# The first two weight tiles of a dense stage, run together by k-tile instead of one after the other

## The chip, the core and the metric

One core of one Trainium2 chip runs the whole program. The time is that of the device, in microseconds, median of the runs. Engines: TensorE (PE in the profile, with PEld for its weight loads), VectorE (DVE), ScalarE (ACT), GpSimd (POOL), and SyncE (SP), which here only issues DMAs.

## The reference

Two layers of a hybrid decoder over a prompt of 1024 tokens and 8 sample tokens that share the weights; model width 1024, everything float32. Each layer is x = x + mixer(rmsnorm(x)), then x = x + ffn(rmsnorm(x)).

```python
# layer 0, mixer: Conformer convolution module
a = h @ w_pw1 + b_pw1
glu = a[..., :D_MODEL] * sigmoid(a[..., D_MODEL:])
c = silu(layernorm(causal_dwconv(glu, w_dw, b_dw)))      # 31 taps
out = c @ w_pw2 + b_pw2
# layer 1, mixer: attention over a window of 128 with sinks, 16 heads, 4 KV heads
qkv = h @ w_qkv;  q, k = rope(q), rope(k)
out = softmax_with_sink(q k^T) v @ w_o
# both layers: gated MLP, D_FF = 2816
g, u = h @ w_in
out = (silu(causal_dwconv(g, w_dw, b_dw)) * u) @ w_down  # 3 taps
```

The outputs are the normed y of both groups and the new convolution, key, value and FFN states.

## The kernel before

**Layout.** Activations lie transposed: channels on the 128 partitions, the 1032 tokens (T) in the free dimension, eight k-tiles of 128 channels (KT). A product in float32 is made of three matmul passes (`PASSES`): each operand is split into a high half in a rounded format and a low half, the rest; the passes are high x high, high x low and low x high. A weight tile is 1024 x 128. For one k-tile it takes 3 passes times 3 column chunks of 344, so 9 matmuls, and 72 for the tile. `dense(side, slot)` (L1389) does one tile: `side` is the PSUM bank group (0 to 2 or 3 to 5), `slot` one of two slots of W. Before it, it waits for the weight tile (`s_w`) and, in `begin_group` (L1383), until the group before the last one has been taken out of PSUM (`s_pr`). With `wait_h` it waits for each k-tile of the activations (`s_h`).

**Weights.** SyncE loads raw tiles into two RAW slots, each load waiting for the split that last read its slot (`load`, L342, and `wo`, L409). GpSimd splits them in `split` (L443): a cast to the high half (L450) and a subtract for the low half (L452), written to the same slot of W. Before it writes, it waits until the matmuls of the tile ahead have started (`s_wstart`, signalled by the first matmul of every `dense` and `down`), since then the slot that it writes is free. So the split of tile n+1 starts when tile n starts on TensorE. `stretch` (L455) is the loop over pairs of splits, in the order in which TensorE uses the tiles.

**Stages.** First pointwise product with the convolution, layer norm, second pointwise product (L1526), first FFN (`ffn`, L1532), QKV (L1561), attention (`attention_pe`), output projection (L1576), second FFN. Every stage but the first begins with two tiles, `dense(0, 0, wait_h=True)` and `dense(1, 1)`. Where an RMS norm stands ahead, the product is made of x times the norm's gain, and the token scale is applied later, when the result is taken out of PSUM. The scale comes out of three hooks that TensorE runs between k-tiles, in banks 6 and 7: `token_sums` (L1424, 18 matmuls of one column over the squares that VectorE has added), `broadcast` (L1433) and `broadcast_samples` (L1441). They stand after k-tile 2 of the first tile and after 1 and 4 of the second.

**Between stages.** VectorE takes the last tile out of PSUM and adds it to x (`x_add`, L688: L693, or L695 with a bias) and at once makes the low halves of the next stage's H (`split_lo`, L653: L657 or, with a gain, L659; in the layer norm's case L854), after ScalarE has made the high half (L1061, L1066, L1132). After the first two halves it adds the last squares (`add_square`, L662, at L666), then it makes the other six. In the layer norm GpSimd multiplies the upper four tiles by the scale (L485) and then splits the second tile of the stage; in attention it scales the probabilities (L491) and then splits the projection's first tile.

Of the kernel before, what the change touches and what calls it, by code (L numbers as in the profile page):

```python
# [1 line left out]

# [11 lines left out]
P = 128  # L30
D = 1024
KT = D // P
# [3 lines left out]
NCH = 3  # L36
CH = T // NCH
# [3 lines left out]
FT = F // P  # L41
# [6 lines left out]
HD = 64  # L48
GROUP = 4
NH = 16  # L50
NKV = 4
# [87 lines left out]
def build(nc, a):  # L139
    ctx = ExitStack()  # L140
    with ctx:
# [8 lines left out]
        W = sb("W", [P, 2, 2, D], F32R)  # L150
# [35 lines left out]
        with ExitStack() as s:  # L186
            H = sb("H", [P, 2, KT, T], F32R, s)
# [8 lines left out]
        PS = ctx.enter_context(nc.psum_tensor("PS", [P, 8, BANK], F32))  # L196
# [39 lines left out]
        s_raw = [sem("raw_loaded0"), sem("raw_loaded1")]  # L236
        s_hi = sem("weight_hi")
        s_go = sem("split_may_start")
        s_w = sem("weight_ready")
        s_wstart = sem("weight_started")  # L240
        s_tr = sem("transposed")
        s_trr = sem("transpose_taken")
        s_mm = sem("dense_done")
# [4 lines left out]
        s_h = sem("h_ready")  # L248
# [80 lines left out]

        UNITS = [(n, p, hf) for n in range(NB) for p in range(2) for hf in range(2)]  # L330
        HEADS, KV_READY = 2 + 2 * KT, 5
        ROW_DMAS = 20
        STORES = 23
        block = ctx.enter_context(nc.Block())
# [103 lines left out]
        @block.gpsimd  # L438
        def _(pool):
            started, ready, hi = Count(), Count(), Count()  # L440
            raw = [Count(), Count()]

            def split(slot, per, free):  # L443
                pool.wait_ge(s_raw[slot], raw[slot].next(per))
                if free:
                    pool.wait_ge(s_wstart, started.at())
                started.n += 1

                pool.sem_inc(s_go, 1)
                nc.gpsimd.tensor_copy(W[:, slot, 0, :], RAW[:, slot, :]).then_inc(s_hi, hi.up())  # L450
                pool.wait_ge(s_hi, hi.at())
                nc.gpsimd.tensor_tensor(W[:, slot, 1, :], RAW[:, slot, :],  # L452
                                                  W[:, slot, 0, :].bitcast(F32), ALU.subtract).then_inc(s_w, ready.up())

            def stretch(count, per=32):  # L455
                with turns(pool, 0, count // 2, {started: 2, ready: 2, hi: 2, raw[0]: per, raw[1]: per}):
                    split(0, per, True)
                    split(1, per, True)

            split(0, 32, False)  # L460
            split(1, 32, True)
            n_ffn = 3 * FT
            tt, cg = Count(), Count()

            def add_conv(i):

                pool.wait_ge(s_tt, tt.next())
                if tt.n > 1:
                    pool.wait_ge(s_cs, tt.at(1))
                nc.gpsimd.tensor_tensor(ACC, ACC, tile(CONV, i), ALU.add).then_inc(s_cs, 1)  # L470
            split(0, 32, True)
            split(1, 32, True)
            split(0, 32, True)
            split(1, 32, True)
            add_conv(0)
            with turns(pool, 3, KT, {started: 2, ready: 2, hi: 2, raw[0]: 32, raw[1]: 32, tt: 1}) as i:
                split(0, 32, True)
                split(1, 32, True)
                add_conv(i - 2)
            split(0, 32, True)  # L480
            add_conv(KT - 2)
            add_conv(KT - 1)
            pool.wait_ge(s_rs, 1)
            for m in range(KT // 2, KT):
                nc.gpsimd.tensor_tensor(CONV[:, m, :], CONV[:, m, :], RS, ALU.mult).then_inc(s_cg, 1)  # L485
            split(1, 32, True)
            stretch(KT - 2 + n_ffn + 4 + KT)

            for u, (n, p, hf) in enumerate(UNITS):
                pool.wait_ge(s_pd, u + 1)  # L490
                nc.gpsimd.tensor_tensor(PX[:, hf], PX[:, hf],  # L491
                                        SMALL[:, hf, 6, :].unsqueeze(2).broadcast_to((P, GROUP, 2 * P)),
                                        ALU.mult).then_inc(s_pn, 1)

            split(0, 64, True)
            split(1, 64, True)
            stretch(KT - 2, 64)
            stretch(n_ffn)

        def attention_dve(dve):  # L500
            v = nc.vector
# [870 lines left out]
        def _(pe):  # L1372
            tr, trr = Count(), Count()
            mm, pr = Count(), Count()
            w, started = Count(), Count()
            h = Count()
# [3 lines left out]
            matmul = nc.tensor.matmul  # L1380
            PASSES = ((0, 0), (0, 1), (1, 0))

            def begin_group():  # L1383

                if pr.due(1):
                    pe.wait_ge(s_pr, pr.at(1))
                pr.n += 1

            def dense(side, slot, wait_h=False, hooks={}):  # L1389
# [14 lines left out]
                        hooks[k]()  # L1404
                last.then_inc(s_mm, mm.up())

            def down(slot):

                pe.wait_ge(s_w, w.next())
                for m in range(4):  # L1410
                    begin_group()
                    side = (m + 1) % 2
                    for t in range(2):
                        for q, (wp, hp) in enumerate(PASSES):
                            for c in range(NCH):
                                last = matmul(PS[:, 3 * side + c, 0:CH],  # L1416
                                              W[:, slot, wp, t * BANK + m * P:t * BANK + (m + 1) * P],
                                              MID[:, t, hp, c * CH:(c + 1) * CH],
                                              start=(t == 0 and q == 0), stop=(t == 1 and q == 2))
                                if m == 0 and t == 0 and q == 0 and c == 0:  # L1420
                                    last.then_inc(s_wstart, started.up())
                    last.then_inc(s_mm, mm.up())
# [97 lines left out]
            for m in range(KT):  # L1520
# [2 lines left out]
                    last = matmul(PS[:, c, 0:CH], ONES, LNSQ[m % 2][:, c * CH:(c + 1) * CH],  # L1523
                                  start=(m == 0), stop=(m == KT - 1))
                last.then_inc(s_sqd, sqd.up())
            dense(0, 0, wait_h=True)  # L1526
            dense(1, 1)
            with turns(pe, 1, KT // 2, {w: 2, started: 2, mm: 2, pr: 2}):
                dense(0, 0)
                dense(1, 1)  # L1530

            def ffn():  # L1532
                dense(0, 0, wait_h=True, hooks={2: token_sums})
                dense(1, 1, hooks={1: broadcast, 4: broadcast_samples})
                dense(0, 0)
                dense(1, 1)
                with turns(pe, 1, FT // 2, {w: 6, started: 6, mm: 12, pr: 12, mid: 2}):
                    dense(0, 0)
                    pe.wait_ge(s_mid, mid.next(2))
                    down(1)  # L1540
                    down(0)
                    dense(1, 1)
                    dense(0, 0)
                    dense(1, 1)
                pe.wait_ge(s_mid, mid.next(2))

                down(0)
                down(1)
# [9 lines left out]
                                  start=True, stop=True)  # L1558
                last.then_inc(s_mm, mm.up())
            before = pr.n  # L1560
            dense(0, 0, wait_h=True, hooks={2: token_sums})  # L1561
            dense(1, 1, hooks={1: broadcast, 4: broadcast_samples})
            dense(0, 0)
            dense(1, 1)
            for t in range(KT):
# [7 lines left out]
            attention_pe(pe, transpose, PASSES, pr)  # L1573

            dense(0, 0, wait_h=True)  # L1576
            dense(1, 1)
            with turns(pe, 1, KT // 2, {w: 2, started: 2, mm: 2, pr: 2}):
                dense(0, 0)
                dense(1, 1)  # L1580
# [65 lines left out]
```

## Time and profile before

| | us |
|---|---|
| Runs | 2670.98, 2670.47, 2668.43 |
| Median | 2670.47 |
| Span of the profiled execution, which is not one of the three | 2671.8 |
| TensorE busy | 2464.1 |
| VectorE busy | 1352.7 |
| GpSimd busy | 772.3 |
| ScalarE busy | 528.5 |
| Mean granted clock of TensorE | 0.957 of full speed |

Times in the profile run from the span's start. A row of the timeline merges like instructions in a row: start, microseconds, engine, line, operation, output <- inputs, count, and in brackets how long the engine was idle before it and what ended that.
### The profile page before, as it was taken

The page shows a single profiled execution, that of the slowest core. Times are in us where ns is not written, and L with a number is a line of the kernel's source. Part 1 is how long each engine was busy: PE and PEld are TensorE (multiplying, and loading weights), DVE is VectorE, ACT ScalarE, POOL GpSimd, SP SyncE. Part 2 cuts the span into 40 slices and gives each one's busy share as a digit, 9 for nine tenths or more (in the row PEclk, how much of TensorE's full clock was granted, in tenths as well). Part 3 has the DMA queues.
Part 4 walks back from the last instruction along what each step waited for, and adds up shares of the span by engine and source line. Part 5 has one row for each costly group of instructions (what it writes and reads, how often), then busy time and mean ns, then how long its engine had stood idle before and what let it go on. Part 6 is the DMA issues. An engine that isn't in the chain of part 4 may idle for free.

```text
span 2671.8 us, 37036 instructions
## 1 busy us (share of the span) xinstructions
PE 2464.1 (92%) x14763; PEld 2360.2 (88%) x14763; DVE 1352.7 (51%) x1227; ACT 528.5 (20%) x914; POOL 772.3 (29%) x400
## 2 busy tenths in 40 slices
PE   3899995699999999999989989889999999999996
PEld 2888884699999999999979967679999999999996
DVE  2688887534444444344464656644444433444444
ACT  2432221421011110111030057612111011011113
POOL 0132321332333333333322223322333333333320
PEclk9898987799999999999999979988999999999998
DMA  5010100111111111111111020011111111111111
GB/s 162 24 32 16 31 16 8 40 40 40 48 47 47 40 47 47 47 47 47 40 39 40 16 60 1 9 32 40 40 48 47 47 41 45 47 47 47 41 38 70
DMA packets 156781, 110.93 MB, mean 42 GB/s; under 512 B 6487, under 2 KB 142055, under 8 KB 156599
## 3 DMA queue, kind: packets, MB, share of 16 engines
q1 hardware_dynamic: 154352, 98.90, 14.4%
q10 hardware_dynamic: 2371, 11.21, 1.4%
q8 instruction: 42, 0.69, 0.1%
q14 instruction: 16, 0.13, 0.0%
HBM read 105.20 MB, written 8.10 MB: 42 GB/s over the span
## 4 chain that ended last, share of the span: by engine, by line
PE 82%; DVE 9%; ACT 3%; issue 3%; DMA 1%; ACTq 1%; DVEq 0%; POOL 0%
PE PS L1398 53%; PE PS L1416 15%; PE PS L1501 5%; DVE CONV L778 2%; PE PS L1289 2%; PE PS L1450 2%; PE PS L1320 2%; PE PS L1292 1%; DVE X L693 1%; ACT WK L1147 1%; DVE WK L874 1%; DMA WK<-in_state_ffn 1%; PE PS L1557 1%; PE PS L1523 1%; DVE WK L666 1%
## 5 line engine op out<-in xcount | busy, mean ns | idle before, releaser
L1398 PE MATMUL PS<-H,W 128*128 128x344 f32 x9504 | 1531.3, 323 | 47.6 <-DVE H L854 21.9
L1398 PEld LDWEIGHTS PS<-H,W 128*128 128x128 f32 x9504 | 1518.0, 190 | 54.4 <-issue 34.2
L450 POOL CAST W<-RAW 128x1024 fp32r<-128x1024 f32 x176 | 195.2, 1109 | 1580.1 <-issue 782.1
L1416 PE MATMUL PS<-MID,W 128*128 128x344 f32 x3168 | 513.7, 322 | 20.4 <-DVE X L693 10.5
L1416 PEld LDWEIGHTS PS<-MID,W 128*128 128x128 f32 x3168 | 504.5, 190 | 27.0 <-DVE X L693 16.5
L452 POOL TENSOR_TENSOR W<-RAW,W 128x1024 fp32r<-128x1024 f32 x176 | 477.8, 2715 | 14.1
L693 DVE TENSOR_TENSOR X<-PS,X 128x1032 f32<-128x1032 f32 (+1 forms) x184 | 226.2, 1230 | 231.2 <-PE PS L1416 183.4
L778 DVE SCALAR_TENSOR_TENSOR CONV<-WK,PAR,CONV 128x1024 f32 (+1 forms) x152 | 223.9, 1473 | 18.0 <-DVE CONV L778 2.0
L898 DVE TENSOR_TENSOR WK<-PS,WK 128x1032 f32<-128x1032 f32 x44 | 54.3, 1233 | 299.9 <-PE PS L1398 297.6
L1154 ACT ACTIVATE MID<-WK 128x1032 fp32r<-128x1032 f32 x44 | 47.1, 1070 | 678.2 <-DVE WK L900 678.2
L874 DVE TENSOR_TENSOR WK<-PS,WK 128x1032 f32<-128x1032 f32 x44 | 54.3, 1233 | 224.0 <-PE PS L1398 223.9
L1501 PE MATMUL PS<-GSPLIT,DIAGA 128*128 128x512 f32 x336 | 97.5, 458 | 31.9 <-ACT DIAGB L1086 19.5
L1501 PEld LDWEIGHTS PS<-GSPLIT,DIAGA 128*128 128x128 f32 x336 | 75.6, 228 | 52.5 <-issue 33.8
L877 DVE SCALAR_TENSOR_TENSOR WK<-WK,FPAR 128x1024 f32<-128x1024 f32 x44 | 79.8, 1815 | 77.6 <-ACT WK L1147 77.6
L902 DVE TENSOR_TENSOR MID<-WK,MID 128x1032 fp32r<-128x1032 f32 x44 | 93.8, 2131 | 50.0 <-ACT MID L1154 50.0
L491 POOL TENSOR_TENSOR PX<-PX,SMALL 128x1024 f32<-128x1024 f32 x32 | 60.6, 1895 | 144.7 <-DVE SMALL L549 144.7
L1146 ACT ACTIVATE GKEEP<-WK 128x10 f32 (+1 forms) x44 | 9.3, 212 | 413.3 <-DVE WK L874 413.3
L1149 ACT ACTIVATE WK<-WK 128x1032 f32<-128x1032 f32 x44 | 47.0, 1068 | 222.1 <-DVE WK L889 222.1
L666 DVE TENSOR_TENSOR WK<-WK 128x1032 f32<-128x1032 f32 x40 | 68.0, 1701 | 21.8 <-ACT WK L1039 21.3
L1039 ACT ACTIVATE WK<-X 128x1032 f32 (+1 forms) x40 | 42.6, 1066 | 182.4 <-DVE X L693 113.4
L1289 PE MATMUL PS<-KR,QS 64*128 64x256 f32 x384 | 67.9, 314 | 9.3 <-DVE QS L528 9.3
L1289 PEld LDWEIGHTS PS<-KR,QS 64*128 64x128 f32 x384 | 54.0, 202 | 24.3 <-issue 14.2
(173 smaller groups left out, 1547.8 us busy)
## 6 DMA issues: line engine op xcount, KB each, us to landing
RAW<-in_ffn_w_in SPq DMA_DIRECT2D x176, 256.0 KB, 3.9
RAW<-in_ffn_w_down SPq DMA_DIRECT2D x88, 256.0 KB, 3.8
RAW<-in_conv_w_pw SPq DMA_DIRECT2D x48, 256.0 KB, 4.0
RAW<-in_attn_w_qkv SPq DMA_DIRECT2D x24, 256.0 KB, 3.8
XIN<-in_x_prompt ACTq DMA_DIRECT2D x8, 512.0 KB, 13.2
RAW<-in_attn_w_o SPq DMA_DIRECT2D x32, 128.0 KB, 2.8
out_y_prompt<-YOUT SPq DMA_DIRECT2D x8, 512.0 KB
WK<-in_const_rope ACTq DMA_DIRECT2D x1, 1032.0 KB, 5.3
```

The costliest lines, as they stand in the source:

```text
L450: nc.gpsimd.tensor_copy(W[:, slot, 0, :], RAW[:, slot, :]).then_inc(s_hi, hi.up())
L452: nc.gpsimd.tensor_tensor(W[:, slot, 1, :], RAW[:, slot, :], W[:, slot, 0, :].bitcast(F32), ALU.subtract).then_inc(s_w, ready.up())
L666: v.tensor_tensor(ACC, ACC, SQ[o], ALU.add).then_inc(s_acc, acc.up())
L693: v.tensor_tensor(x, side(s), x, ALU.add).then_inc(s_pr, pr.up())
L778: v.scalar_tensor_tensor(c, GL[:, k:k + SEQ], par(i, R_DW + k), c, ALU.mult, ALU.add).then_inc(s_v, own.up())
L874: v.tensor_tensor(chunks(GB[:, 2:2 + T]), side(s), chunks(RS), ALU.mult).then_inc(s_pr, pr.up())
L877: v.scalar_tensor_tensor(t, GB[:, 1:1 + SEQ], fpar(f, base + FR_W + 1), t, ALU.mult, ALU.add).then_inc(s_v, own.up())
L902: v.tensor_tensor(MID[:, q, 1, :], MM, MID[:, q, 0, :].bitcast(F32), ALU.subtract).then_inc(s_mid, mid.up())
L1289: matmul(out, QS[rows, p, qp, g * P:(g + 1) * P], KR[rows, kp, p, n * P:n * P + 2 * P], start=(g % 2 == 0 and q == 0), stop=False, skip_gr ...
L1398: last = matmul(PS[:, 3 * side + c, 0:CH], W[:, slot, wp, k * P:(k + 1) * P], H[:, hp, k, c * CH:(c + 1) * CH], start=(k == 0 and q == 0), ...
L1416: last = matmul(PS[:, 3 * side + c, 0:CH], W[:, slot, wp, t * BANK + m * P:t * BANK + (m + 1) * P], MID[:, t, hp, c * CH:(c + 1) * CH], st ...
L1501: last = matmul(PS[:, 6 + c, :], diagonal[:, wp, :], GSPLIT[:, gp, col:col + BANK], start=(k == 0 and q == 0), stop=(k == NT - 1 and q == 2))
```

## The change

A new `dense_pair` does the first two tiles of the five stages behind the first. It waits for both weight tiles and opens both PSUM groups, then goes through the k-tiles once: wait for the k-tile of H, its 9 matmuls for slot 0 into banks 0 to 2, its 9 for slot 1 into banks 3 to 5. Slot 0 signals `s_wstart` with its first matmul at k-tile 0, slot 1 with its first at k-tile 7. The groups are signalled done after k-tile 7 of each. The hooks stand after k-tiles 1, 3 and 5. On GpSimd, `split_second` splits the second tile of each of these stages; in the place of the wait for `s_wstart` it waits for the count of done groups (`s_mm`) that the stage ahead ends with (for the output projection, QKV's). `halve` is the body that both splits share. The order of the splits is as it was. `MM_PW1` and so on are those counts. The first pointwise stage stays as it is. The blank lines at the head of the file are gone, so that lines move up by 16 and then down with the additions.

```diff
--- before.py
+++ after.py
@@ -329,6 +313,11 @@
 
         UNITS = [(n, p, hf) for n in range(NB) for p in range(2) for hf in range(2)]
         HEADS, KV_READY = 2 + 2 * KT, 5
+        MM_PW1 = 2 * KT
+        MM_PW2 = MM_PW1 + KT
+        MM_FFN = 2 * FT + FT // 2 * 8
+        MM_QKV = MM_PW2 + MM_FFN + (NH + 2 * NKV) * HD // P + 2 + KT
+        MM_WO = MM_QKV + KT
         ROW_DMAS = 20
         STORES = 23
         block = ctx.enter_context(nc.Block())
@@ -446,11 +435,22 @@
                     pool.wait_ge(s_wstart, started.at())
                 started.n += 1
 
+                halve(slot)
+
+            def halve(slot):
+
                 pool.sem_inc(s_go, 1)
                 nc.gpsimd.tensor_copy(W[:, slot, 0, :], RAW[:, slot, :]).then_inc(s_hi, hi.up())
                 pool.wait_ge(s_hi, hi.at())
                 nc.gpsimd.tensor_tensor(W[:, slot, 1, :], RAW[:, slot, :],
                                                   W[:, slot, 0, :].bitcast(F32), ALU.subtract).then_inc(s_w, ready.up())
+
+            def split_second(per, done):
+
+                pool.wait_ge(s_raw[1], raw[1].next(per))
+                pool.wait_ge(s_mm, done)
+                started.n += 1
+                halve(1)
 
             def stretch(count, per=32):
                 with turns(pool, 0, count // 2, {started: 2, ready: 2, hi: 2, raw[0]: per, raw[1]: per}):
@@ -483,8 +483,14 @@
             pool.wait_ge(s_rs, 1)
             for m in range(KT // 2, KT):
                 nc.gpsimd.tensor_tensor(CONV[:, m, :], CONV[:, m, :], RS, ALU.mult).then_inc(s_cg, 1)
-            split(1, 32, True)
-            stretch(KT - 2 + n_ffn + 4 + KT)
+            split_second(32, MM_PW1)
+            stretch(KT - 2)
+            split(0, 32, True)
+            split_second(32, MM_PW2)
+            stretch(n_ffn - 2)
+            split(0, 32, True)
+            split_second(32, MM_PW2 + MM_FFN)
+            stretch(2 + KT)
 
             for u, (n, p, hf) in enumerate(UNITS):
                 pool.wait_ge(s_pd, u + 1)
@@ -493,9 +499,11 @@
                                         ALU.mult).then_inc(s_pn, 1)
 
             split(0, 64, True)
-            split(1, 64, True)
+            split_second(64, MM_QKV)
             stretch(KT - 2, 64)
-            stretch(n_ffn)
+            split(0, 32, True)
+            split_second(32, MM_WO)
+            stretch(n_ffn - 2)
 
         def attention_dve(dve):
             v = nc.vector
@@ -1404,6 +1412,26 @@
                         hooks[k]()
                 last.then_inc(s_mm, mm.up())
 
+            def dense_pair(hooks={}):
+
+                pe.wait_ge(s_w, w.next(2))
+                begin_group()
+                begin_group()
+                for k in range(KT):
+                    pe.wait_ge(s_h, h.next())
+                    for slot in range(2):
+                        for q, (wp, hp) in enumerate(PASSES):
+                            for c in range(NCH):
+                                last = matmul(PS[:, 3 * slot + c, 0:CH], W[:, slot, wp, k * P:(k + 1) * P],
+                                              H[:, hp, k, c * CH:(c + 1) * CH],
+                                              start=(k == 0 and q == 0), stop=(k == KT - 1 and q == 2))
+                                if k == slot * (KT - 1) and q == 0 and c == 0:
+                                    last.then_inc(s_wstart, started.up())
+                        if k == KT - 1:
+                            last.then_inc(s_mm, mm.up())
+                    if k in hooks:
+                        hooks[k]()
+
             def down(slot):
 
                 pe.wait_ge(s_w, w.next())
@@ -1523,15 +1551,13 @@
                     last = matmul(PS[:, c, 0:CH], ONES, LNSQ[m % 2][:, c * CH:(c + 1) * CH],
                                   start=(m == 0), stop=(m == KT - 1))
                 last.then_inc(s_sqd, sqd.up())
-            dense(0, 0, wait_h=True)
-            dense(1, 1)
+            dense_pair()
             with turns(pe, 1, KT // 2, {w: 2, started: 2, mm: 2, pr: 2}):
                 dense(0, 0)
                 dense(1, 1)
 
             def ffn():
-                dense(0, 0, wait_h=True, hooks={2: token_sums})
-                dense(1, 1, hooks={1: broadcast, 4: broadcast_samples})
+                dense_pair(hooks={1: token_sums, 3: broadcast, 5: broadcast_samples})
                 dense(0, 0)
                 dense(1, 1)
                 with turns(pe, 1, FT // 2, {w: 6, started: 6, mm: 12, pr: 12, mid: 2}):
@@ -1558,8 +1584,7 @@
                                   start=True, stop=True)
                 last.then_inc(s_mm, mm.up())
             before = pr.n
-            dense(0, 0, wait_h=True, hooks={2: token_sums})
-            dense(1, 1, hooks={1: broadcast, 4: broadcast_samples})
+            dense_pair(hooks={1: token_sums, 3: broadcast, 5: broadcast_samples})
             dense(0, 0)
             dense(1, 1)
             for t in range(KT):
@@ -1573,8 +1598,7 @@
             attention_pe(pe, transpose, PASSES, pr)
 
 
-            dense(0, 0, wait_h=True)
-            dense(1, 1)
+            dense_pair()
             with turns(pe, 1, KT // 2, {w: 2, started: 2, mm: 2, pr: 2}):
                 dense(0, 0)
                 dense(1, 1)
```

## Rows read from the trace of the kernel before

**Rows 1.** The page, busy us of each engine (share of the span) and instructions.
```profile
PE 2464.1 (92%) x14763; PEld 2360.2 (88%) x14763; DVE 1352.7 (51%) x1227; ACT 528.5 (20%) x914; POOL 772.3 (29%) x400
```

**Rows 2.** Waits of TensorE, 440 to 2660 us: total us, times, longest us.
```profile
PE PS L1398 <- DVE H L659: 16.5, 6, 3.3
```

**Rows 3.** Timeline, opening of the first feed-forward stage: start, us, engine, line, operation.
```profile
592.32 1.29 DVE L695 SCALAR_TENSOR_TENSOR X<-PS,PAR,X 128x1032 f32<-128x1032 f32 x1 [6.46 <-PE PS L1398]
...
593.53 2.49 DVE L659 SCALAR_TENSOR_TENSOR H<-X,PAR,H 128x1032 fp32r<-128x1032 f32 x2
...
594.96 3.06 PE L1398 MATMUL PS<-H,W 128*128 128x344 f32 x18 [2.68 <-DVE H L659]
...
595.60 1.31 POOL L450 CAST W<-RAW 128x1024 fp32r<-128x1024 f32 x1 [10.83 <-issue]
...
597.00 3.22 POOL L452 TENSOR_TENSOR W<-RAW,W 128x1024 fp32r<-128x1024 f32 x1
...
616.74 1.04 POOL L450 CAST W<-RAW 128x1024 fp32r<-128x1024 f32 x1 [16.52 <-PE PS L1398]
...
617.86 2.38 POOL L452 TENSOR_TENSOR W<-RAW,W 128x1024 fp32r<-128x1024 f32 x1
```

**Rows 4.** The chain that ended last, in order of time: start, us, what.
```profile
597.94 3.38 DVE H L659
...
601.36 2.94 PE PS L1398 x9
...
604.31 3.33 PE PS L1430 x18
...
619.26 1.78 PE PS L1437 x16
...
625.60 38.56 PE PS L1398 x243
...
1385.42 1.80 PE PS L1430 x18
...
1403.71 27.18 PE PS L1398 x171
...
1884.14 38.56 PE PS L1398 x243
```

**Rows 5.** Timeline, openings of QKV and of the second feed-forward stage.
```profile
1373.46 1.23 DVE L693 TENSOR_TENSOR X<-PS,X 128x1032 f32<-128x1032 f32 x1 [0.99 <-PE PS L1416]
...
1376.09 4.35 PE L1398 MATMUL PS<-H,W 128*128 128x344 f32 x18 [2.67 <-DVE H L659]
...
1850.52 1.23 DVE L693 TENSOR_TENSOR X<-PS,X 128x1032 f32<-128x1032 f32 x1 [6.46 <-PE PS L1398]
...
1853.14 4.61 PE L1398 MATMUL PS<-H,W 128*128 128x344 f32 x18 [2.67 <-DVE H L659]
```

**Rows 6.** Timeline, the second pointwise stage and the end of its first two tiles.
```profile
494.31 2.92 PE L1398 MATMUL PS<-H,W 128*128 128x344 f32 x9 [19.16 <-DVE H L854]
...
498.48 3.25 POOL L452 TENSOR_TENSOR W<-RAW,W 128x1024 fp32r<-128x1024 f32 x1
...
513.03 1.29 DVE L695 SCALAR_TENSOR_TENSOR X<-PS,PAR,X 128x1032 f32 x1 [0.94 <-PE PS L1398]
...
513.09 1.04 POOL L450 CAST W<-RAW 128x1024 fp32r<-128x1024 f32 x1 [11.36 <-PE PS L1398]
...
524.37 1.29 DVE L695 SCALAR_TENSOR_TENSOR X<-PS,PAR,X 128x1032 f32 x1 [6.67 <-PE PS L1398]
```

**Rows 7.** Timeline, before and in the output projection's first two tiles.
```profile
1721.71 2.37 POOL L452 TENSOR_TENSOR W<-RAW,W 128x1024 fp32r<-128x1024 f32 x1
...
1757.17 6.05 PE L1398 MATMUL PS<-H,W 128*128 128x344 f32 x27 [3.74 <-DVE H L657]
...
1782.44 1.23 DVE L693 TENSOR_TENSOR X<-PS,X 128x1032 f32 x1 [6.58 <-PE PS L1398]
```

**Rows 8.** Windows: stretch, length, PE, PEld, DVE, ACT, POOL busy, PEclk, DMA, GB/s.
```profile
1376.00:1378.00 2.00, 1.91 (x7) 1.94 (x8) 2.00 (x2) 2.00 (x3) 1.04 (x1) 0.50 0.00 0
```

## The prediction

> **What bounds the kernel now.** I read the page first: TensorE is busy 92% of the span [rows 1], so an edit pays only where it closes a gap of TensorE's or shortens matmuls, and it costs wherever it opens a gap. Next the waits of TensorE between 440 and 2660 us [rows 2]: the matmuls of `dense` (L1398) wait 16.5 us in six waits for low halves of H that VectorE makes at L659. Then the openings of the five stages that the change touches. I call P the end of the stage ahead (where the last `x_add` begins) and T the end of the stage's first two tiles.
>
> The first feed-forward stage is typical [rows 3]. P is 592.32. VectorE makes the first two low halves, TensorE starts at 594.96 and has only 18 matmuls to do (k-tiles 0 and 1). Meanwhile GpSimd splits the second weight tile: its cast starts after the first matmul and its subtract at 597.00. While that runs, the next low half of VectorE takes 3.38 us [rows 4] in place of 1.25 (two in 2.49 us [rows 3]); the engines shut each other out. TensorE idles until 601.36 and is slow afterwards: nine matmuls take 2.94 us, twice their usual time, and the 18 one-column matmuls of the token sums 3.33 us against 1.80 in the QKV stage [rows 4]. In the long run a matmul takes 38.56/243 = 0.1587 us [rows 4]. The row at 625.60 begins with the last 27 matmuls of tile 1, so T = 625.60 + 4.28 = 629.9, and T - P is 37.6 us. By the same rows it is 1403.71 + 4.28 - 1373.46 = 34.5 for QKV and 1884.14 + 4.28 - 1850.52 = 37.9 for the second feed-forward [rows 4, 5].
>
> **The change part by part.** *Interleaving.* No matmul is added. A pair is 144 x 0.1587 = 22.85 us, and with token sums (1.80), broadcast (1.78) and the sample broadcast (0.3, what is left between 619.26 + 1.78 + 4.28 and 625.60) 26.7 us [rows 4]. One k-tile now feeds 18 matmuls, 2.86 us, more than VectorE's 1.25 us for a half or even 2.5 with a square's addition between, so the waits inside a pair go. The hooks at k = 1, 3, 5 stand 5.7 us apart, longer than any step between them. I cost them at nothing beyond their matmuls; the cover is the pair itself. The two `begin_group` at its head wait for the last `x_add`, which precedes the first half in VectorE's order: nothing. Six banks are used, the hooks use banks 6 and 7: nothing.
>
> *The second tile ahead.* `dense_pair` waits for both weight tiles before its first matmul. `split_second` waits for the last matmul of the stage ahead, so GpSimd's cast can start no sooner than P + 0.1. It runs beside an `x_add` that reads PSUM and takes 1.29 us with a cast beside it and 1.29 without [rows 3, 6]. It ends at P + 1.15 and the subtract is due at P + 1.2, just as VectorE wants its first low half (593.53 is P + 1.21). If GpSimd is first, the tile is ready at P + 3.6 (1.12 + 2.38 [rows 3]) and the half at P + 4.8. If VectorE is first, the half is ready at P + 2.5, the subtract gets its 2.3 us after it, and the tile is ready at P + 4.8. Either way TensorE starts at about P + 4.9 instead of P + 2.64. Bounds: P + 3.7, if neither shuts the other out, and P + 6.1, if two halves go ahead. I take 4.9, since both orders give it. After 4.9 us of idleness I expect the low clock: 18 matmuls took 4.35 and 4.61 us after gaps of only 2.67 us [rows 5], at a granted clock of 0.50, the 1.2 GHz level [rows 8], against 2.86 at full speed, so 1.5 to 1.75; 27 took 6.05 against 4.28 [rows 7]. I take 1.8 per cold start. T - P is then 4.9 + 26.7 + 1.8 = 33.4: a gain of 4.2, 1.1 and 4.5 us in the three stages, 9.8 together.
>
> *Second pointwise stage.* GpSimd is busy with the layer norm's multiplies first, and the subtract ends at 498.48 + 3.25 = 501.7 [rows 6]. `split_second` comes after them too, so this tile is not a moment earlier, and TensorE, which now starts at 494.31 with k-tile 0, has to wait for it until 501.8. Then 22.85 + 1.8 give T = 526.5 against 524.35 now (the second `x_add` starts at 524.37 [rows 6]): a loss of 2.1. Bounds of the cold start: 1.0 and 4.
>
> *Output projection.* GpSimd is free after 1721.71 + 2.37 [rows 7], the second RAW tile was loaded long before, and its split ends near 1727.6, under sample attention, whose VectorE step at that time copies out of PSUM. The first matmul stays at 1757.17, T is 1757.17 + 22.85 + 1.8 = 1781.8 against 1782.4 [rows 7]: a gain of 0.6.
>
> *What is late next: the third tile.* W has two slots. Slot 0 is in use until k-tile 7 of the pair, so the split of tile 3 may start only with the signal that the pair's second tile gives at k = 7, nine matmuls (1.43 us) before T. Today that split starts with tile 2, 72 matmuls (11.4 us) before it is needed, and is hidden. From the start of a signalling matmul to a tile ready I read 3.8 us: that matmul was at 616.4 (619.26 less 18 x 0.1587 [rows 4]), the cast at 616.74, the subtract done at 620.24 [rows 3]. TensorE then waits 3.8 - 1.4 = 2.4 us at T, in each of the five stages: 12.0 us. Where the cast starts at once, as at 513.09 [rows 6], it is 2.2; with a subtract held up by VectorE (3.22 or 3.25 [rows 3, 6] for 2.38) it is 3.3. VectorE's first two-input step after T comes behind an ACT step, later than the subtract starts, so I take 2.4. Tile 4 has 11.4 us for its split: nothing. The gap itself may drop the clock. Of the three gaps of 2.64 to 2.67 us at P, two did (4.35 and 4.61 us for 18 matmuls) and one hardly (3.06) [rows 3, 5]; one drop costs 1.6. I take half of it, 0.8 per gap: 4.0 us, bounds 0 and 8.
>
> The Trainium skill, "TensorE: Matmul & The Clock Gate", section "HAM oscillation — how this bites in real kernels", blames the fall of the clock on long idle gaps and not on short ones like this. By that rule nothing would be added at T and the sum would be 4.0 us lower. The trace speaks against it in two of three cases.
>
> *DMAs and queues.* The load of a RAW tile waits for the split before it in that slot; splits of second tiles end sooner or alike, so no load is later. SP passes nothing new. GpSimd has nothing queued behind `split_second` but tile 3, which could not start anyway.
>
> **Sum.** Gains 9.8 + 0.6, losses 2.1 + 12.0 + 4.0: 7.7 us slower. The profiled execution spans 2671.8 us, 1.3 above the median of the three runs, 2670.5; I add to the median: **2678.2 us**. A change of 0.2% (5.3 us) is about what a measurement of this kernel can tell from none.
>
> **Rivals.**
> 1. *The clock holds in the five short gaps at T* (the page's rule above, and the 18 matmuls in 3.06 us [rows 3]). Then 2678.2 - 4.0 = 2674.2, which is hardly a difference. Against: two of three gaps.
> 2. *The wait for two tiles costs nothing at P*, because the subtract finds room beside VectorE's halves; the pair starts at P + 2.7. Three times 2.2 less: 2671.6. Against: 3.38 us for a half beside a subtract [rows 4].
> 3. *Faster*: tile 3 is not late, its start signal is seen in time, or the pair leaves slot 0 sooner than I read. The decisive point is whether signal to tile (3.8 us) stays under what is left of the pair (1.4). Without that wait and its clock, 2678.2 - 16.0 = 2662.2. For: nothing in the rows; against: two slots and 1.04 + 2.38 us of GpSimd work [rows 3].
> 4. *Tile 3 collides with VectorE at T*: subtract 3.25 instead of 2.38, five times 0.9 more: 2682.7. For: the subtract was held up in the openings [rows 3, 6].
> That the second tile isn't earlier at all holds in one stage of five already, and is counted.
>
> **Numbers.** My forecast 0.55, rival 1 0.17, rival 2 0.07, rival 3 0.07, rival 4 0.14. Range: from rival 2's edge to rival 4 with a clock drop in every gap, 2672 to 2686; it leaves out rival 3 and a part of rival 2 and of the tails. Faster by over 0.2%: rival 3, 0.07. Within 0.2%, up to 2675.8: rival 2, most of rival 1 and the low edge of the forecast, 0.21. Slower by over 0.2%: 0.72.
>
> **What the changed profile would show.** `dense_pair` starts 4.9 us after P in both feed-forward stages and QKV, at 501.8 in the second pointwise stage, and after that no idle time before T. T - P of 33 to 34 us. At each of five T a wait of TensorE for GpSimd's L452 of 2.2 to 3.3 us, for which there is no row today, with the cast starting 1.1 to 1.3 us before T. No half of VectorE over 3 us inside the pairs. I am wrong if the waits at T are missing or under 1 us, if the pair starts within 3 us of P, or if matmuls of the pair run at other than 0.159 us once warm.

## The result and the profile after

The changed kernel takes 2685.77 us (median of 4 runs, 2684.36 to 2686.16) against 2670.41 of the kernel before on the same chip: ratio 1.0061, 95% interval 1.0049 to 1.0073, 15.4 us slower. Forecast were 7.7 us slower, 2678.2, in a range of 2672 to 2686. The side was right, the size half of what was measured. On another chip the same comparison gave 1.0047 (1.0033 to 1.0062), 11.3 us. One execution of run 9 below took 6262.21 us, which nothing on record explains, and the figures of that run are those of its other five.

The profiled execution took 2686.07 us, its span 2684.3, so some 1.8 us lie around a span. By that the profiled execution of the kernel before (span 2671.8) took about 2673.6, which is 3 us over its median. The two spans differ by 12.5 us, and that is what the two traces can explain.

Waits of TensorE in the changed kernel, 440 to 2680 us (total us, times, longest); L1425 are the matmuls of `dense_pair`, L1406 those of `dense`, L445 is the subtract, L667 the low half:

```profile
PE PS L1425 <- POOL W L445: 31.4, 2, 26.6
...
PE PS L1406 <- POOL W L445: 12.3, 5, 2.5
...
PE PS L1425 <- DVE H L667: 9.7, 2, 4.9
```

Of the six waits for halves [rows 2], three stood at the head of a stage and three inside it. Those inside are gone; at the heads two are left, and the third is now one of seven waits for GpSimd's subtract: two ahead of a pair (26.6 us in the second pointwise stage, where the layer norm is part of it, and 4.8 us in a feed-forward stage), and five of about 2.5 us for the third tile, which the kernel before did not have.

The first feed-forward stage of the changed kernel, timeline, against [rows 3]:

```profile
598.77 1.29 DVE L703 SCALAR_TENSOR_TENSOR X<-PS,PAR,X 128x1032 f32<-128x1032 f32 x1 [6.47 <-PE PS L1406]
...
598.89 1.04 POOL L443 CAST W<-RAW 128x1024 fp32r<-128x1024 f32 x1 [7.69 <-issue]
...
599.98 4.67 DVE L667 SCALAR_TENSOR_TENSOR H<-X,PAR,H 128x1032 fp32r<-128x1032 f32 x2
...
600.00 2.35 POOL L445 TENSOR_TENSOR W<-RAW,W 128x1024 fp32r<-128x1024 f32 x1
...
603.59 7.65 PE L1425 MATMUL PS<-H,W 128*128 128x344 f32 x36 [4.86 <-DVE H L667]
...
626.61 5.95 PE L1425 MATMUL PS<-H,W 128*128 128x344 f32 x36
...
631.48 1.04 POOL L443 CAST W<-RAW 128x1024 fp32r<-128x1024 f32 x1 [29.12 <-PE PS L1425]
...
632.60 2.35 POOL L445 TENSOR_TENSOR W<-RAW,W 128x1024 fp32r<-128x1024 f32 x1
...
635.00 5.31 PE L1406 MATMUL PS<-H,W 128*128 128x344 f32 x23 [2.44 <-POOL W L445]
```

P is 598.77. Cast and subtract run at once and the two low halves take 4.67 us instead of 2.49. TensorE starts at 603.59, which is P + 4.82, and has no further wait in the pair: 36, 36, 36 and 36 matmuls with the hooks between. The pair ends at 635.00 - 2.44 = 632.56, T - P = 33.8; it is 33.9 in QKV and 33.5 in the second feed-forward. The cast for tile 3 starts at 631.48, 1.1 us before T, and TensorE waits 2.44 us for the subtract.

The same places in the other stages:

```profile
501.73 24.48 PE L1425 MATMUL PS<-H,W 128*128 128x344 f32 x144 [26.57 <-POOL W L445]
...
528.72 6.55 PE L1406 MATMUL PS<-H,W 128*128 128x344 f32 x30 [2.51 <-POOL W L445]
...
1768.92 25.63 PE L1425 MATMUL PS<-H,W 128*128 128x344 f32 x144 [3.74 <-DVE H L665]
...
1797.07 3.10 PE L1406 MATMUL PS<-H,W 128*128 128x344 f32 x18 [2.52 <-POOL W L445]
...
1866.73 4.60 DVE L667 SCALAR_TENSOR_TENSOR H<-X,PAR,H 128x1032 fp32r<-128x1032 f32 x2
...
1866.78 3.46 POOL L445 TENSOR_TENSOR W<-RAW,W 128x1024 fp32r<-128x1024 f32 x1
...
1870.30 7.46 PE L1425 MATMUL PS<-H,W 128*128 128x344 f32 x36 [4.79 <-POOL W L445]
```

The second pointwise stage starts at 501.73 and ends at 528.72 - 2.51 = 526.2, the output projection runs from 1768.92 to 1797.07 - 2.52 = 1794.55. By the durations VectorE was first in the second feed-forward stage, where the subtract took 3.46 us, and GpSimd in the first, where it took 2.35; the start times lie within 0.05 us of each other. Both starts are 4.8 us after P.

The granted clock behind the gap at T of the first feed-forward stage (stretch, length, busy time of PE, PEld, DVE, ACT, POOL, PEclk, DMA, GB/s):

```profile
634.00:636.00 2.00, 1.00 (x3) 1.00 (x4) 2.00 (x1) 1.18 (x1) 1.13 (x2) 0.70 0.00 0
...
636.00:638.00 2.00, 2.00 (x8) 2.00 (x8) 1.96 (x2) 0.00 (x0) 1.92 (x2) 0.50 0.56 155
```

The clock is at its 1.2 GHz level in the matmuls of tile 3. It was so behind four of the five gaps (not in the output projection).

**Where the gain in the openings lies.** In the three stages with hooks T - P fell by 3.8, 0.6 and 4.4 us, 8.8 together. These rows of the kernel before show what that is made of (timeline, then two windows):

```profile
601.36 2.94 PE L1398 MATMUL PS<-H,W 128*128 128x344 f32 x9 [3.35 <-DVE H L659]
...
607.57 11.69 PE L1398 MATMUL PS<-H,W 128*128 128x344 f32 x63
...
1383.72 1.70 PE L1398 MATMUL PS<-H,W 128*128 128x344 f32 x9 [3.28 <-DVE H L659]
...
1859.57 2.48 PE L1398 MATMUL PS<-H,W 128*128 128x344 f32 x9 [1.83 <-DVE H L659]
...
1865.32 12.48 PE L1398 MATMUL PS<-H,W 128*128 128x344 f32 x63
```

```profile
608.00:610.00 2.00, 2.00 (x8) 2.00 (x8) 0.21 (x1) 0.08 (x1) 0.00 (x0) 0.50 0.00 0
...
1866.00:1868.00 2.00, 2.00 (x8) 2.00 (x8) 0.07 (x1) 0.00 (x0) 0.00 (x0) 0.50 0.00 0
```

Between P and T TensorE waited 6.0, 5.9 and 4.5 us before and waits 4.8 in each stage now, 2.0 us less in all. The other 6.8 us are matmuls that run faster: in both feed-forward stages of the kernel before the clock stayed low for some 10 us behind the wait inside the stage, and 63 matmuls took 11.69 and 12.48 us where those of QKV took 10.21. So most of the gain is a gain of clock.

### The profile page after: what moved, and what is told of

Read it like the earlier page. It is cut to its first block and busy times, and to the rows that moved or that the text cites. A ratio compares the mean times of both kernels' runs of the same rounds, so it can differ in the third digit from the quotient of the medians.

```text
span 2684.3 us, 37019 instructions
## 1 busy us (share of the span) xinstructions
PE 2460.3 (92%) x14763; PEld 2358.7 (88%) x14763; DVE 1347.8 (50%) x1227; ACT 528.3 (20%) x914; POOL 769.5 (29%) x400
## 5 line engine op out<-in xcount | busy, mean ns | idle before, releaser
L1406 PE MATMUL PS<-H,W 128*128 128x344 f32 x8784 | 1404.7, 322 | 17.6 <-POOL W L445 12.3
L1406 PEld LDWEIGHTS PS<-H,W 128*128 128x128 f32 x8784 | 1396.2, 189 | 22.0 <-POOL W L445 8.2
L1444 PE MATMUL PS<-MID,W 128*128 128x344 f32 x3168 | 513.4, 323 | 20.4 <-DVE X L701 10.5
L1444 PEld LDWEIGHTS PS<-MID,W 128*128 128x128 f32 x3168 | 504.2, 190 | 26.9 <-DVE X L701 16.4
L445 POOL TENSOR_TENSOR W<-RAW,W 128x1024 fp32r<-128x1024 f32 x176 | 478.4, 2718 | 14.1
L1425 PE MATMUL PS<-H,W 128*128 128x344 f32 x720 | 126.4, 339 | 44.8 <-POOL W L445 31.4
L1425 PEld LDWEIGHTS PS<-H,W 128*128 128x128 f32 x720 | 122.6, 203 | 46.5 <-POOL W L445 32.2
L1529 PEld LDWEIGHTS PS<-GSPLIT,DIAGA 128*128 128x128 f32 x336 | 74.9, 225 | 52.3 <-issue 33.9
```

What stands on the lines that cost most here:

```text
L445: nc.gpsimd.tensor_tensor(W[:, slot, 1, :], RAW[:, slot, :], W[:, slot, 0, :].bitcast(F32), ALU.subtract).then_inc(s_w, ready.up())
L1406: last = matmul(PS[:, 3 * side + c, 0:CH], W[:, slot, wp, k * P:(k + 1) * P], H[:, hp, k, c * CH:(c + 1) * CH], start=(k == 0 and q == 0), ...
L1425: last = matmul(PS[:, 3 * slot + c, 0:CH], W[:, slot, wp, k * P:(k + 1) * P], H[:, hp, k, c * CH:(c + 1) * CH], start=(k == 0 and q == 0), ...
L1444: last = matmul(PS[:, 3 * side + c, 0:CH], W[:, slot, wp, t * BANK + m * P:t * BANK + (m + 1) * P], MID[:, t, hp, c * CH:(c + 1) * CH], st ...
L1529: last = matmul(PS[:, 6 + c, :], diagonal[:, wp, :], GSPLIT[:, gp, col:col + BANK], start=(k == 0 and q == 0), stop=(k == NT - 1 and q == 2))
```

## The experiments

All times are medians, and differences in us are those of medians, against the kernel before on the same chip in the same hour; three groups, three chips. The ratio and its interval are the comparison's own estimate, which lies up to 2 us from the quotient of the medians. The changed kernel itself was not run on the chip of runs 1 to 4.

**1. A third slot of W.** In both feed-forward stages and QKV; W2 lies beside MID in memory that is free there, and `dense(0, 2)` reads tile 3 from it.

```diff
+            W2 = sb("W2", [P, 2, D], F32R, s)
+            def split_third(per):
+                pool.wait_ge(s_raw[0], raw[0].next(per))
+                started.n += 1
+                halve(0, W2)
+                split(1, per, True)
...
-                dense(0, 0)
+                dense(0, 2)
```

> The changed kernel with a third slot of W for the third tile, in the three stages where memory is free for it (both feed-forward stages and QKV); GpSimd splits the third tile right behind the second. Theory A (the wait for the third tile, 2.44 us, and the clock that falls in it, about 1.65 us, are the main loss): both go in three stages, so 12.3 us less than the changed kernel, about 2673.5; T - P stays at 33.5 to 34. Rival B (the loss lies in the late start of the pair, P + 4.8, and in the wait for two tiles in the second pointwise stage): the third slot gives under 2 us, 2684 or more. Rival C (more GpSimd work in the opening holds VectorE's halves up): T - P grows by 2 us or more and takes back half of the gain, about 2680.

Measured 2673.97 against 2672.07, ratio 1.0004 (0.9995 to 1.0013). First feed-forward stage:

```profile
601.09 2.35 POOL L449 TENSOR_TENSOR W<-RAW,W 128x1024 fp32r<-128x1024 f32 x1
...
603.38 2.04 POOL L447 CAST W<-RAW 128x1024 fp32r<-128x1024 f32 x1
...
604.67 7.68 PE L1441 MATMUL PS<-H,W 128*128 128x344 f32 x36 [4.86 <-DVE H L681]
...
633.75 16.49 PE L1422 MATMUL PS<-H,W 128*128 128x344 f32 x103
```

The third tile's cast and subtract follow the second's, the pair starts 4.82 us after P (599.85), and the tile behind it starts at once, with no wait: T - P is 33.8 as before. Only the two stages without a third slot still show the wait (5.0 us in two). The change's loss of 11.3 to 15.4 us has gone to 1.9 (1.1 by the ratio): theory A, nearly to the number. The extra GpSimd work in the opening does not lengthen it; that a pair needs a half only every 2.86 us would explain it.

**2. The early split without the pair.**

```diff
-                dense_pair(hooks={1: token_sums, 3: broadcast, 5: broadcast_samples})
+                dense(0, 0, wait_h=True, hooks={2: token_sums})
+                dense(1, 1, hooks={1: broadcast, 4: broadcast_samples})
```

> The changed kernel with dense_pair undone: the second tile's split stays ahead of the stage, the two tiles run one after the other again with the hooks at their old places. Theory A: tile 3 is hidden again and the waits in the middle of tile 1 go with the early split, so T - P is 33.5 to 34 in three stages while the second pointwise stage and the output projection are as in the kernel before: 2670.4 - 3.8 - 0.6 - 4.4 = 2661.6. Rival B (the early split is itself harmful at P, since it collides with the first halves): the start moves to P + 4.8 with waits after it, 2668 to 2675. Rival C (only the interleaving closes the waits, since one tile uses halves as fast as VectorE makes them): TensorE waits again inside tile 1, T - P 36 or more, about 2670.

Measured 2663.16, ratio 0.9960 (0.9946 to 0.9974): 8.9 us faster than the kernel before (10.7 by the ratio).

```profile
593.14 4.68 DVE L667 SCALAR_TENSOR_TENSOR H<-X,PAR,H 128x1032 fp32r<-128x1032 f32 x2
...
593.17 2.35 POOL L445 TENSOR_TENSOR W<-RAW,W 128x1024 fp32r<-128x1024 f32 x1
...
596.76 6.03 PE L1406 MATMUL PS<-H,W 128*128 128x344 f32 x27 [4.87 <-DVE H L667]
...
621.01 19.20 PE L1406 MATMUL PS<-H,W 128*128 128x344 f32 x120
```

The start is P + 4.83 here too (P is 591.93), and T is 621.01 + 4.28 = 625.3, T - P = 33.4, no more than with the pair. In QKV and the second feed-forward stage TensorE starts at P + 2.63 and waits twice more, 2.3 us together, and T - P is 33.7 and 32.4, again no more than with the pair. So beside the early split the interleaving adds nothing to the gain in the openings: one tile uses a half in 1.43 us and VectorE makes one in 1.22 once nothing shuts it out. Rivals B and C fall. The measured 8.9 us also say that the slow openings of the kernel before, of which there is one trace, are its usual ones for the most part.

**3. The second split ahead of the layer norm's multiplies.** With the pair.

```diff
+            split_second(32, MM_PW1)
             pool.wait_ge(s_rs, 1)
             for m in range(KT // 2, KT):
                 nc.gpsimd.tensor_tensor(CONV[:, m, :], CONV[:, m, :], RS, ALU.mult).then_inc(s_cg, 1)
-            split_second(32, MM_PW1)
```

> The changed kernel with the second pointwise stage's split_second moved ahead of the layer norm's multiplies on GpSimd, where GpSimd is idle. Theory A: the pair starts at 494.3 with the first half instead of at 501.7, limited by VectorE's halves and the low clock, T near 520.5 instead of 526.2: 5.5 us less than the changed kernel, about 2680. Rival B (the first halves come too slowly for an early start to matter, or the clock stays low longer): under 2 us less, 2684 or more.

Measured 2677.59, ratio 1.0018 (1.0009 to 1.0028), 5.5 us slower than the kernel before, where the change alone was 11.3 and 15.4 slower.

```profile
451.43 1.04 POOL L443 CAST W<-RAW 128x1024 fp32r<-128x1024 f32 x1
...
495.46 24.73 PE L1425 MATMUL PS<-H,W 128*128 128x344 f32 x144 [19.16 <-DVE H L862]
...
522.70 7.49 PE L1406 MATMUL PS<-H,W 128*128 128x344 f32 x36 [2.52 <-POOL W L445]
```

The pair starts with the first half and ends at 522.70 - 2.52 = 520.2; TensorE fell idle 1.14 us later than in the trace of the changed kernel (495.46 - 19.16 = 476.30 against 501.73 - 26.57 = 475.16), so T comes 7.2 us sooner than 526.2, somewhat more than the 5.5 expected.

**4. The pair without the early split.** The last two lines stand for all five stages.

```diff
-                pe.wait_ge(s_w, w.next(2))
+                pe.wait_ge(s_w, w.next())
...
                     for slot in range(2):
+                        if k == 0 and slot == 1:
+                            pe.wait_ge(s_w, w.next())
...
-            split_second(32, MM_PW2)
+            split(1, 32, True)
```

> The changed kernel with the interleaving kept and the early split undone: the second tile's split starts with the first matmul again, the pair waits for it before its first matmul on slot 1. Theory A: start at P + 2.64, then a wait until the split ends at P + 7.9, T - P about 35 in three stages instead of 33.7, T of the second pointwise stage 1.4 sooner, of the output projection 2 later, the waits for tile 3 all there: about 5 us more than the changed kernel, 2690.5. Rival B (the wait for two tiles ahead of the pair is what costs): faster than the changed kernel, 2682 or less.

Measured 2689.59, ratio 1.0058 (1.0042 to 1.0073), 17.5 us slower than the kernel before.

```profile
599.92 1.65 PE L1427 MATMUL PS<-H,W 128*128 128x344 f32 x9 [2.68 <-DVE H L667]
...
601.95 3.22 POOL L445 TENSOR_TENSOR W<-RAW,W 128x1024 fp32r<-128x1024 f32 x1
...
605.23 6.07 PE L1427 MATMUL PS<-H,W 128*128 128x344 f32 x27 [3.66 <-POOL W L445]
...
635.06 15.23 PE L1406 MATMUL PS<-H,W 128*128 128x344 f32 x85 [2.44 <-POOL W L445]
```

Nine matmuls at P + 2.64, then 3.66 us of waiting for the subtract; T - P = 635.06 - 2.44 - 597.28 = 35.3, 1.5 more than with the early split (35.3 and 35.7 in QKV and the second feed-forward, 1.3 and 2.2 more). The wait for both tiles ahead of a pair is not what costs. Against the kernel before (37.6, 34.5, 37.9) the pair alone gains in the two feed-forward stages, where the low clock was long before.

**5. The change once more.**

> The changed kernel once more, beside the other three of this group on the same chip. Terms read from its first profile: gains of 3.8, 0.6 and 4.4 us in three stages, losses of 1.9 and 0.4 in the other two, five waits of 2.47 and four falls of the clock at 1.65: 12.4 slower than the kernel before. If the first comparison (15.4) was the true size, 15 again; if part of it was chance in where the clock falls, 12 to 13.

Measured 2683.46 against 2672.12 of the kernel before (18 runs from 2664.56 to 2676.50), 11.3 us. The two comparisons lie on both sides of the 12.4 us of the terms.

**6. The gap at T filled.** The work is the same; the results of the added matmuls are read by nobody. In the three stages with hooks TensorE also waits before them until bank 6 has been read.

```diff
+            def fill():
+                for _ in range(14):
+                    matmul(PS[:, 6, 0:CH], W[:, 1, 0, 0:P], H[:, 0, 0, 0:CH], start=True, stop=True)
...
             dense_pair()
+            fill()
```

> The changed kernel with 14 idle matmuls (2.2 us, of the finished tile, into PSUM bank 6, read by nobody) on TensorE right behind each of the five pairs, where it waits 2.47 us for tile 3 anyway. Theory A (a fall of the clock in that gap costs 1.65 us each, in four of five): the clock stays up there, 6.6 us less than the changed kernel, the waits themselves still end at T + 2.47. Rival B (the matmuls behind the gap are slow for another reason, weights just written or PSUM): within 1 us of the changed kernel. Rival C (the filling itself delays tile 3's matmuls): slower than the changed kernel.

Measured 2678.58, ratio 1.0026 (1.0016 to 1.0036), 4.9 us less than the change in the same group (2683.46). Timeline and clock of the first feed-forward stage:

```profile
627.74 2.36 PE L1438 MATMUL PS<-H,W 128*128 128x344 f32 x14
...
630.38 14.92 PE L1406 MATMUL PS<-H,W 128*128 128x344 f32 x93 [0.28 <-POOL W L445]
```

```profile
630.00:632.00 2.00, 1.72 (x11) 1.62 (x11) 1.97 (x2) 0.53 (x1) 1.36 (x2) 1.00 0.05 12
```

Tile 3 still starts 2.5 us after T (630.38), but at full clock; in this profile the clock fell behind none of the five gaps, in that of run 5 behind all five. The profile is of the fastest of the eleven executions, 5.9 us under their median, so it may show the clock at its best. The waits cost 12.3 us; the falls cost 4.9 more by the medians and 6.6 to 8.3 by the traces, at 1.65 each.

**7. The early split without the pair, and the split ahead of the layer norm** (edits of 2 and 3 together).

> The early split without interleaving (as in the run that undid dense_pair) and with the second pointwise stage's second split moved ahead of the layer norm's multiplies. Theory A: the cast and subtract no longer hold up VectorE's halves after 496, so T of that stage comes 2 to 3 us sooner: 2.5 less than without the move, about 2660.5. Rival B (that stage is bound by the layer norm's own chain of halves and by the clock): within 1 us.

Measured 2661.66, ratio 0.9967 (0.9954 to 0.9979), against 0.9960 without the move, on another chip; by medians it is 10.5 us faster than the kernel before against 8.9. The ratios put the move at a loss and the medians at a gain of 1.6 us, neither clear of the intervals, and the trace shows 0.9 in that stage: the 2.5 us of theory A are not borne out.

```profile
495.62 3.73 DVE L862 TENSOR_TENSOR H<-WK,H 128x1032 fp32r<-128x1032 f32 x3
...
502.59 1.23 DVE L862 TENSOR_TENSOR H<-WK,H 128x1032 fp32r<-128x1032 f32 x1 [1.01 <-ACT H L1140]
...
506.12 1.69 PE L1406 MATMUL PS<-H,W 128*128 128x344 f32 x9 [0.54 <-DVE H L862]
...
521.67 1.29 DVE L703 SCALAR_TENSOR_TENSOR X<-PS,PAR,X 128x1032 f32 x1 [6.69 <-PE PS L1406]
```

VectorE's halves are free of GpSimd now (three in 3.73 us), but each of the next waits 1 us for ScalarE, whose silu and copy take 2.24 us per tile, and TensorE waits 0.54 us for the half. From first matmul to T it is 521.63 - 492.51 = 29.1 us, 0.9 less than in the kernel before (30.0). By these waits VectorE, and through it TensorE, is held by ScalarE there; no run tests it.

**8. The second split behind all halves of H.** As 7, and in three stages `split_second` also waits until `s_h` counts all halves of the stage:

```diff
-            split_second(32, MM_PW2)
+            split_second(32, MM_PW2, 3 * KT)
```

> As the run with the second pointwise stage's split moved, and in both feed-forward stages and QKV the second tile's split waits until VectorE has made all eight halves of H, since one tile after the other needs it only some 14 us after P. Theory A (what costs in the openings is GpSimd and VectorE shutting each other out, whenever the split falls into the making of the halves): start at P + 2.64, no half over 1.4 us, T - P near 31 instead of 33.5, so 7.5 less than without this, about 2653. Rival B (the clock's fall after the gap at P and VectorE's own pace bound it): T - P 32.5 or more, within 3 us. Rival C (the split comes too late and tile 2 waits): a wait for L445 between the tiles, T - P 34 or more.

Measured 2655.69, ratio 0.9946 (0.9930 to 0.9961), 16.4 us faster than the kernel before and 6.0 faster than 7 in the same group.

```profile
591.85 2.49 DVE L669 SCALAR_TENSOR_TENSOR H<-X,PAR,H 128x1032 fp32r<-128x1032 f32 x2
...
593.28 5.93 PE L1408 MATMUL PS<-H,W 128*128 128x344 f32 x27 [2.68 <-DVE H L669]
...
602.97 1.04 POOL L443 CAST W<-RAW 128x1024 fp32r<-128x1024 f32 x1 [19.88 <-DVE H L669]
...
617.43 14.77 PE L1408 MATMUL PS<-H,W 128*128 128x344 f32 x92
```

P is 590.64. The halves take 1.25 us each, TensorE starts at P + 2.64, the cast follows the last half, and T - P is 617.43 + 4.28 - 590.64 = 31.1; 31.6 and 31.2 in the other two stages. Theory A. The three openings are 31.1, 31.6 and 31.2 against 33.4, 33.7 and 32.4 in run 2, and no wait for GpSimd stands between the two tiles.

**9. The same again**, on a third chip.

> The fastest version so far once more (early split without interleaving, the splits in three stages after all halves of H, in the second pointwise stage ahead of the layer norm's multiplies), for comparison on the same chip: ratio to the kernel before 0.993 to 0.996, about 16 us less.

Measured 2659.17 against 2670.60, ratio 0.9950 (0.9936 to 0.9964), 11.4 us faster. T - P is 31.1, 31.6 and 31.2 again.

**10. The gap at P filled.** As 8, with nine matmuls of constants ahead of the first tile in three stages.

> The same with nine idle matmuls of constants (2.2 us, into PSUM bank 6, read by nobody) on TensorE in the gap between P and P + 2.64 of both feed-forward stages and QKV. Theory A (the clock falls in that gap because TensorE stands idle, 1.6 us each time): no fall after P in the three stages, T - P 29.5 instead of 31, 4 to 5 us less, about 2651. Rival B (these falls are not tied to the gap): within 1 us. Rival C (the filling outlasts the gap): TensorE's first matmul on the half comes later than P + 2.8, no gain or a loss.

Measured 2652.01, ratio 0.9926 (0.9913 to 0.9939), 18.6 us faster than the kernel before and 7.2 faster than 9.

```profile
589.35 2.17 PE L1441 MATMUL PS<-CST 128*128 128x128 f32 x18
...
592.19 3.07 PE L1408 MATMUL PS<-H,W 128*128 128x344 f32 x18 [0.67 <-DVE H L669]
...
1369.93 1.67 PE L1408 MATMUL PS<-H,W 128*128 128x344 f32 x9 [1.73 <-DVE H L669]
```

```profile
592.00:594.00 2.00, 1.81 (x11) 1.84 (x12) 2.00 (x3) 2.00 (x3) 0.00 (x0) 1.00 0.00 0
```

The first matmul on a half comes at P + 2.64 as before (P is 589.55) and the clock stays at 1.00 in all three openings; T - P is 30.3 (29.5 was expected: VectorE's pace of 1.22 us, with the squares' addition between, now makes TensorE wait 0.4 us before the third k-tile). The nine matmuls stand as 18 in the profile.

T - P is 30.3 in the second feed-forward stage too, but 31.6 in QKV, as in run 9: there two additions of squares come between the halves, and TensorE loses in a wait of 1.73 us what the clock gives. So the openings of the two traces differ by 0.8, 0.0 and 0.9 us, 1.7 of the 7.2 measured. The spans differ by 8.2 us, and 2.0 of these lie ahead of the first filled gap (P is 589.55 here and 591.58 in run 9). That the falls in the three gaps go is shown; that their going gave the 7.2 us is not.

## Why the prediction was right in its mechanism and short in its size

Positive is faster.

| Term, us | forecast | trace after |
|---|---|---|
| First feed-forward, QKV, second feed-forward: T - P | +4.2, +1.1, +4.5 | +3.8, +0.6, +4.4 |
| Output projection | +0.6 | -0.4 |
| Second pointwise stage | -2.1 | -1.9 |
| Five waits for tile 3 | -12.0 | -12.35 |
| Clock behind them | -4.0 | -6.6 (four falls, 1.65 each) |
| Sum | -7.7 | -12.4 |

The start at P + 4.9 whichever engine is first came as worked out (4.82, 4.82, 4.76), both orders among them. The wait for the third tile, from two slots and 3.8 us between signal and tile, was right within 0.1 us. Run 1, which takes away wait and fall together, and run 6, which takes away the falls alone, show the wait to be the main cost.

**The step that failed is the clock.** "I take half of it, 0.8 per gap: 4.0 us": the clock fell behind four of five gaps in one profile and behind all five in another, so the term was 6.6 to 8.3. In the traces of runs 1, 3 and 4 it fell behind one of two, four of five and three of five gaps, in all 17 of 22. One fall costs what was said: 23 matmuls in 5.31 us [the row at 635.00] against 3.65 at 0.1587. The same holds for the cold starts, "I take 1.8 per cold start". In the three stages with hooks they cost 2.3, 2.4 and 2.1 (T - P less the start and 26.7), in the output projection 144 matmuls took 25.6 us, 2.8 over full speed. That turned a gain of 0.6 into a loss of 0.4. The forecast also gave as the reason for its gain in the openings that waits go; 6.8 of the 8.8 us were clock (rows above), so both sides of its sum hung on where the clock falls. The Trainium skill, "TensorE: Matmul & The Clock Gate", section "HAM oscillation — how this bites in real kernels", gives long idle gaps as the ones to avoid. Read so that short ones leave the clock up (rival 1, 0.17), it does not hold here for gaps of 2.5 us: the granted clock of 0.50 at 636 and its 1.00 with the gap filled say otherwise, and the measurement decides. The trace of before had it right in two of three gaps, and I gave it half weight.

**The second shortfall is the base.** The sum of the terms explains the 12.5 us between the two spans, not the 15.4 between the medians. I took 2671.8 as 1.3 over the median; with what lies around a span it was 3 over. I argue, but have not shown, that the difference lies in where the clock fell: in that execution nine matmuls after the gap at 598 ran at half speed and so did the token sums [rows 4], which made the openings look longer, and so the gain larger, than in a usual one. Run 2 makes that at most half of the 3 us: against the trace of before its openings are 10.5 us shorter, and it measured 8.9 us (10.7 by the ratio). The kernel before alone varies over 12 us on one chip, and the clock with it: of the 18 executions beside run 5, the two fastest (2664.6 and 2665.0) had a mean granted clock of 0.960, the two slowest (2675.4 and 2676.5) of 0.955 and 0.956. Where the 3 us come from stays open. Two stretches that the change does not touch also differ: sample attention's 16 matmuls took 3.75 us instead of 2.05, the end of the kernel was 2 us shorter.

Rival 2 (the wait for two tiles costs nothing at P) and rival 3 (tile 3 not late) are out by the waits shown. Rival 4 (tile 3's subtract held up by VectorE) is out as well: it took 2.35 us at 632.60, and all five waits are 2.44 to 2.52 us.

What I did not see at all: the forecast said that the interleaving closes the waits inside the opening. Run 2 shows that with the split moved one tile after the other is as fast there. My own numbers had it: 1.43 us of matmuls per k-tile against 1.25 per half.

## What to carry to other kernels

Running two tiles together keeps both buffers busy to the end, so with two buffers the third tile's preparation was exposed, 2.4 to 2.5 us in each of five stages; before interleaving, count from which signal the next buffer is refilled and how long that takes. When two engines shut each other out, look first for a place in time where one of them is idle: moving the split behind the halves gave 6.0 us over run 7, and the whole of run 8 is 16.4 us faster than the kernel before on one chip and 11.4 on another, with no new buffer. A short gap on TensorE has a second price in the clock, about 1.65 us here, and idle matmuls put into the five gaps at T returned 4.9 us. Where another engine's pace stands behind the gap, as in run 10, the trace shows little of that coming back. Before calling an opening better for shorter waits, count how much of it is clock.

## What was unexpected

The clock fell in gaps of about 2.5 us most of the time (nine of ten in two profiles of the changed kernel, 17 of 22 with those of runs 1, 3 and 4), and with the gaps filled it fell in none of the five in the profile taken. Even so the clock's part differs from one execution to the next: of the eleven executions with the gaps filled the fastest took 2672.7 us and the slowest 2679.8.

If VectorE and GpSimd ask for the same moment, either may win from one stage to the next in one execution (subtract 2.35 us in one stage, 3.46 in another), and here it made no difference to the end: TensorE starts 4.8 us after P either way.
